# Moving the low weight parts of the expert products to GpSimd, and feeding VectorE's one-hot operations from PSUM

### Which function is being tuned?

```python
def peer_ffn(h, wq, sub_keys, u_tab, v_tab):
    ...                                    # top 16 of 128 x 128 experts per head, 8 heads
    idx = (e1 * PEER_N_KEYS + e2).reshape(n_blk, PEER_TOK_BLOCK, n_sel)
    gate = jax.nn.softmax(cv, axis=-1).reshape(n_blk, PEER_TOK_BLOCK, n_sel)
    ...
    act = jax.nn.gelu(jnp.einsum('td,ted->te', hh, u_tab[ii]).astype(f32), approximate=False)
    return jnp.einsum('te,ted->td', gg * act, v_tab[ii].astype(f32)).astype(hh.dtype)
```

### What was edited?

GpSimd's loop over the groups of a layer is extended up to the main loop, and VectorE's low parts in the woven loop and in the 18 tiles behind it are taken out. ScalarE copies the turned selection in two operations instead of one: the weights to other banks of PSUM, the column indices to SBUF. The row indices are read where TensorE left them in PSUM. The column one-hot becomes a three-operand operation (tensor, scalar per partition, tensor), its weight being a PSUM column repeated along the row.

```diff
-        selT = part(26624, 3, T)
+        col2 = part(26624, T)
...
+        w_sel = bank[:, 2:4, 0:P]
...
             with pool.Fori(0, DEPTH) as l:
                 for s in range(1, SLOTS):
                     low_part(l * GROUPS, s)
-                with pool.Fori(1, G_AHEAD + PURE + 1) as g:
+                with pool.Fori(1, G_MAIN) as g:
                     for s in range(SLOTS):
                         low_part(l * GROUPS + g, s)
...
-                    act.activation(selT[:, :, t * P:(t + 1) * P],
-                                   bank[:, t, 0:3 * P].rearrange("p (a t) -> p a t", a=3),
-                                   ACT.Copy).then_inc(sem("sel_turned_out"), 1)
+                    act.activation(w_sel[:, t, :], bank[:, t, 2 * P:3 * P], ACT.Copy)
+                    act.activation(col2[:, t * P:(t + 1) * P], bank[:, t, P:2 * P], ACT.Copy
+                                   ).then_inc(sem("sel_turned_out"), 1)
...
                     dve.tensor_tensor(one1[:, parity], bc(iota_f[:, :], 1, BATCH),
-                                      bc(selT[:, 0, bass.ds(j * BATCH, BATCH)], 2, P), ALU.is_equal)
+                                      bc(bank[:, bass.ds(i, 1), j * BATCH:(j + 1) * BATCH].rearrange("p a t -> p (a t)"), 2, P),
+                                      ALU.is_equal)
                     for t in range(BATCH):
-                        at = bass.ds(j * BATCH + t, 1)
-                        ins = dve.tensor_scalar(one2[:, parity, t, :], iota_f[:, :], selT[:, 1, at], selT[:, 2, at],
-                                                ALU.is_equal, ALU.mult)
+                        at = bass.ds(i * P + j * BATCH + t, 1)
+                        ins = dve.scalar_tensor_tensor(one2[:, parity, t, :], iota_f[:, :], col2[:, at],
+                                                       w_sel[:, bass.ds(i, 1), j * BATCH + t:j * BATCH + t + 1].rearrange("p a t -> p (a t)").to_broadcast([P, P]), ALU.is_equal, ALU.mult)
...
                         for j in batches_of(q):
-                            one_hots(i * (BATCHES // MIXED) + j, j % 2)
-                        low_part(G_AHEAD + PURE + 1 + q // SLOTS + i * (WOVEN // SLOTS), q % SLOTS)
+                            one_hots(i, j, j % 2)
...
-                for g in range(G_AHEAD + PURE + 1 + MIXED * WOVEN // SLOTS, G_MAIN):
-                    for s in range(SLOTS):
-                        low_part(g, s)
```

More of the change, by code:

```diff
@@ L1565, in _, with one_hots @@
                                               bc(gsum[:, side], 2, TOPK), ALU.mult).then_inc(sem("selected"), 1)
-                def one_hots(j, parity):
-                    dve.wait_ge(sem("spread"), l * BATCHES + j + 1)
+                def one_hots(i, j, parity):
+                    dve.wait_ge(sem("spread"), l * BATCHES + i * (BATCHES // MIXED) + j + 1)
                     dve.tensor_tensor(one1[:, parity], bc(iota_f[:, :], 1, BATCH),
-                                      bc(selT[:, 0, bass.ds(j * BATCH, BATCH)], 2, P), ALU.is_equal)
+                                      bc(bank[:, bass.ds(i, 1), j * BATCH:(j + 1) * BATCH].rearrange("p a t -> p (a t)"), 2, P),
+                                      ALU.is_equal)
                     for t in range(BATCH):
-                        at = bass.ds(j * BATCH + t, 1)
-                        ins = dve.tensor_scalar(one2[:, parity, t, :], iota_f[:, :], selT[:, 1, at], selT[:, 2, at],
-                                                ALU.is_equal, ALU.mult)
+                        at = bass.ds(i * P + j * BATCH + t, 1)
+                        ins = dve.scalar_tensor_tensor(one2[:, parity, t, :], iota_f[:, :], col2[:, at],
+                                                       w_sel[:, bass.ds(i, 1), j * BATCH + t:j * BATCH + t + 1].rearrange("p a t -> p (a t)").to_broadcast([P, P]), ALU.is_equal, ALU.mult)
                     ins.then_inc(sem("hot_ready"), 1)
```

### What does the profiler show before the change?

How to read it: one execution, slowest core, us unless ns; L and a number is a source line. 1 busy time by engine, 2 the same in 40 slices (tenths; PEclk the granted TensorE clock), 3 DMA queues, 4 the chain that set the end, 5 groups by cost and what they waited for, 6 DMA issues and landing times.

```text
span 2601.4 us, 50026 instructions
## 1 busy us (share of the span) xinstructions
PE 2513.5 (97%) x17674; PEld 2355.9 (91%) x17674; DVE 1667.6 (64%) x2952; ACT 1312.4 (50%) x2016; POOL 878.5 (34%) x349
## 2 busy tenths in 40 slices
PE   7999998999999999999989999989999999999998
PEld 6999998999999999888879999989999999988887
DVE  8455721599895555777684565326998945557776
ACT  4575444455444444555545754444554444445554
POOL 5865765595000000000067667657940000000000
PEclk8999999999999999999989999999999999999999
DMA  5543453455665766777545334434555666667775
GB/s 192 177 132 120 156 176 125 135 169 195 219 218 195 230 201 219 246 241 240 189 157 170 130 131 162 146 130 153 177 196 203 233 202 217 203 221 242 240 241 168
DMA packets 187146, 487.73 MB, mean 187 GB/s; under 512 B 14464, under 2 KB 81024, under 8 KB 182400
## 3 DMA queue, kind: packets, MB, share of 16 engines
q1 hardware_dynamic: 180384, 444.83, 52.2%
q10 hardware_dynamic: 6624, 41.16, 4.1%
HBM read 451.34 MB, written 34.60 MB: 187 GB/s over the span
## 4 chain that ended last, share of the span: by engine, by line
PE 83%; DVE 8%; issue 4%; ACT 3%; POOL 2%; DVEq 0%; ACTq 0%; DMA 0%; POOLq 0%
PE banks L777 27%; PE banks L439 15%; PE banks L441 15%; PE banks L440 15%; PE banks L754 4%; POOL w_lo L377 2%; PE banks L589 1%; DVE arena L1464 1%; ACT w_hi L808 1%; PE banks L702 1%; PE banks L673 1%; PE banks L654 1%; PE banks L412 0%; DVE arena L1399 0%; DVE arena L1296 0%
## 5 line engine op out<-in xcount | busy, mean ns | idle before, releaser
L377 POOL TENSOR_TENSOR w_lo<-ring,w_hi 128x1024 fp32r<-128x1024 f32 x345 | 878.2, 2560 | 1710.8 <-ACT w_hi L808 1710.6
L808 ACT ACTIVATE w_hi<-ring 128x1024 fp32r<-128x1024 f32 x777 | 817.8, 1055 | 407.3 <-PE banks L777 330.4
L439 PE MATMUL banks<-h_r,w_hi 128*128 128x256 f32 x3408 | 984.9, 289 | 35.9 <-DVE h_r L1269 32.8
L441 PE MATMUL banks<-h_r,w_lo 128*128 128x256 f32 x3408 | 970.6, 285 | 0.0
L440 PE MATMUL banks<-h_r,w_hi 128*128 128x256 f32 x3408 | 970.5, 285 | 0.0
L439 PEld LDWEIGHTS banks<-h_r,w_hi 128*128 128x128 f32 x3408 | 659.5, 194 | 45.4 <-DVE h_r L1269 36.5
L440 PEld LDWEIGHTS banks<-h_r,w_hi 128*128 128x128 f32 x3408 | 660.4, 194 | 3.0 <-issue 0.5
L441 PEld LDWEIGHTS banks<-h_r,w_lo 128*128 128x128 f32 x3408 | 659.6, 194 | 0.0
L1582 DVE TENSOR_TENSOR w_lo<-ring,w_hi 128x1024 fp32r<-128x1024 f32 x432 | 526.6, 1219 | 79.6 <-ACT w_hi L808 79.6
L777 PE MATMUL banks<-w_hi,o_r 128*128 128x512 f32 x2048 | 558.9, 390 | 0.0
L777 PEld LDWEIGHTS banks<-w_hi,o_r 128*128 128x128 f32 x2048 | 380.5, 188 | 75.3
(11 more groups left out here) (242 smaller groups left out, 2469.0 us busy)
## 6 DMA issues: line engine op xcount, KB each, us to landing
ring<-in_stream SPq DMA_DIRECT2D x780, 512.0 KB, 3.3
gates_dram<-o_f ACTq DMA_DIRECT2D x32, 1024.0 KB, 4.8
o_f<-gates_dram SPq DMA_DIRECT2D x32, 1024.0 KB, 7.3
arena<-in_mem ACTq DMA_DIRECT2D x2, 1024.0 KB, 9.4
arena<-in_keys ACTq DMA_DIRECT2D x2, 1024.0 KB, 4.8
arena<-in_c_decay ACTq DMA_DIRECT2D x2, 768.0 KB, 5.0
x<-in_x SPq DMA_DIRECT2D x4, 256.0 KB, 4.0
out_dram<-arena SPq DMA_DIRECT2D x4, 256.0 KB, 2.6
```

The source lines that it names most:

```text
L377: pool.tensor_tensor(w_lo[:, s, :], ring[:, s, :], w_hi[:, s, :], ALU.subtract).then_inc(sem(f"low{s}"), 1)
L439: pe.matmul(out, lhs[0], rhs[0], start=first, stop=False)
L441: return pe.matmul(out, lhs[1], rhs[0], start=False, stop=last)
L808: act.activation(w_hi[:, s, :], ring[:, s, :], ACT.Copy).then_inc(sem(f"high{s}"), 1)
```

### How fast was the old version?

| quantity | before |
|---|---|
| median of 3 runs | 2603.16 us (2602.86 to 2604.34) |
| the profiled execution's own time | 2603.22 us |
| span of the profile | 2601.4 us |
| TensorE busy | 2513.5 us (97%) |
| VectorE busy | 1667.6 us (64%) |
| ScalarE busy | 1312.4 us (50%) |
| GpSimd busy | 878.5 us (34%) |
| VectorE low parts, L1582 | 432, mean 1219 ns |
| GpSimd low parts, L377 | 345, mean 2560 ns |
| column one-hots, L1575 | 512, mean 342 ns |

### What did the forecast say?

TensorE was taken to bound the kernel where the change acts, so only its idle gaps could be won: 0.41 and 1.68 us, 2.1 us in each of two layers, 4.2 us, to 2599.0 us; 8 in 10 within 2594.0 to 2604.5.

### Faster or slower?

Run time stayed within half a per cent, down by 0.19%.

The changed kernel took 2598.37 us (median of 16 runs, 2596.46 to 2604.54), the kernel before 2603.56 us in the same comparison. The ratio is 0.9981, with a 95% interval of 0.9974 to 0.9988: about 5 us, 0.19%, faster.

What follows compares the result with a forecast made beforehand.

Steps and rivals of the forecast that it cites:

- TensorE bounds the stage: From 622 to 850 us TensorE is busy 225.00 of 228 us at full clock; only its 3 us idle per layer can be won.
- VectorE's load is worth nothing in itself: Taking low parts of about 1.2 us from VectorE, busy 177.13 of 228 us, frees an engine that has room already.
- 58 low parts a layer: Low parts of about 1.2 us each that the forecast counted as taken from VectorE per layer.
- the gap at the second pass: TensorE's 1.68 us idle, while VectorE goes round its loop (2.93 us of issue) after late low parts, should go.
- the gap at the first start: TensorE's 0.41 us idle, with the row one-hot (2.88 us against 0.69) behind GpSimd's low part, goes with a PSUM operand.
- The sum: Both gaps closed: 2.1 us in each of two layers, 4.2 us, to 2599.0 us.
- The prediction's chances: Whole kernel: faster by over 0.2% 0.34, within 0.2% 0.55, slower by over 0.2% 0.11.
- GpSimd keeps up: GpSimd needs at worst 2.93 us per low part, against TensorE's 4.4 us per woven tile and 2.87 us behind the loop.
- The way to slower: Three-operand one-hot still waits for GpSimd's low parts: 1.2 us more for some 56 tiles, about 2670 us; slower by over 0.2%: 0.11.

### Why was the prediction right?

The main cause of the measured 5 us is that TensorE's two short gaps in each layer's woven loop, both ended by VectorE's one-hots, are closed. The woven stage, from the turn (transpose) of the selection's second half to the zeroing of the banks behind the last one-hot product, fell from 178.00 to 175.39 us in each layer, 2.61 us twice; the remainder of the profile took 2245.4 us before and 2245.7 us after.

- **That TensorE bounds the stage and VectorE's load is worth nothing in itself.** Right. 133 us of busy time left VectorE, and between 626 and 800 us it waits for TensorE instead, 57.3 us. (The prediction counted 58 low parts a layer as moved; they are 56, and its sum doesn't use them.) With the low parts kept on VectorE, but the operands in PSUM and the two passes written out, the kernel took 2597.78 us, no more than the 2598.37 us of the full change, and the stage of layer 2 was 175.40 us long.
- **That the gap at the second pass, 1.68 us, comes from VectorE going round its loop behind its last low part, and would go.** Right. With the two passes written out alone, low parts and operands untouched, the stage fell by 1.94 us a layer and the kernel took 2600.57 us (ratio 0.9986, 0.9976 to 0.9995). The full change removes the low part in front of the turn instead: VectorE's sequencer takes the branch at 700.7 us and not at 708.9, and the first operands of the second pass are made from 703.67 us on, for a product at 712.88. The turn was also shorter, which the prediction didn't have: from the branch to the next record 0.3 us passed in the changed kernel (700.7 to 701.0) and 3.6 us before (708.9 to 712.5). With 3.6 us too VectorE would have been ready, by estimate from these rows, before 708, well ahead of the product at 712.88, so the gain doesn't hang on it. Why the turn was short stays open: with the low parts moved and both one-hots on SBUF it was 0.3 us too, with the row index from PSUM besides it was 2.8 us. The Trainium skill, "Runtime: NRT & Kernel Launch" under "Instruction fetch mechanics", says that a taken branch to a target outside the instructions at hand forces a fetch before execution goes on. The gap of 2.93 us of issue, absent once the loop is written out, agrees; that it is a fetch, as the Trainium skill would have it, no run here shows, and the same turn took 0.3 us in the changed kernel.
- **That the gap at the first start, 0.41 us, comes from the row one-hot behind GpSimd's low part, and goes with an operand in PSUM.** Right. With the PSUM operands alone the row one-hot took 689 ns at most, where two had taken 2876 ns and more, and the stage fell by 0.61 us a layer. The kernel's time, 2602.55 us (ratio 0.9998, 0.9988 to 1.0008), can't show so little.
- **The sum, 2.1 us a layer, 4.2 us in all, 2599.0 us.** This is the step that was off, in size: it was 2.61 us a layer, 5.2 us in all. The two gaps were taken at their idle time, 0.41 and 1.68 us, and each cost about 0.2 us more (0.61 and 1.94). A matmul of a steady stream is 283 ns long and follows the last by 120 ns, so when the stream stops, some 160 ns of what the profile calls busy are already lost; and the first block behind the gap at the second pass takes 1.16 us, without a gap 1.05. For the larger gap 1.68 + 0.16 + 0.11 = 1.95, against 1.94 measured. The smaller comes to 0.68 that way, 0.07 more than the measured 0.61. The prediction's chances had a border at a gain of 0.2%; the measured 0.19%, with an interval of 0.12 to 0.26%, lies on it, so on which side it fell is luck.
- **That GpSimd keeps up.** Right, and with more room than was allowed: between 622 and 850 us its low parts took 2369 to 2446 ns, and it stood idle for 83.7 us waiting for ScalarE's high parts. The 2.93 us that the prediction took as the worst were the mean of 22 low parts of the kernel before, and single ones of these took up to 4.52 us.
- **The way to slower: the three-operand operation still waits for GpSimd, about 2670 us.** It didn't happen: all 512 took 334 to 348 ns. But the hazard is real in the other forms. With the low parts moved and both one-hots on SBUF operands the kernel took 2656.55 us, with the row index from PSUM and the column form unchanged 2636.72 us; 72 and 74 of the 512 column one-hots took over 1 us. They cost 53 and 33 us, less than the 70 us that stand behind the prediction's 2670. So the operands in PSUM win only 0.61 us a layer, and they are what keeps the move of the low parts from costing 53 us.

The Trainium skill, "SBUF — State Buffer" under "Who interferes with whom", states that a VectorE instruction with two SBUF inputs contends with a GpSimd instruction that reads SBUF, that one in a two-port mode, which a scalar operation may enter, contends with GpSimd too, that whoever issues first holds the ports for its whole instruction, and that a VectorE instruction with at most one SBUF input outside those modes doesn't contend. The traces agree in each form: up to 2876 ns for the row one-hot with two SBUF tensors and 690 with one, up to 2544 ns for the scalar form on SBUF, 348 for the three-operand form with one SBUF tensor and an SBUF scalar. That the scalar form ran in a two-port mode no run here shows.

### What carries over to other kernels?

Where one engine is busy all the time but for a few gaps, look for what ended each gap, and ask for the least that closes it: here one loop written out and the one-hots' operands in PSUM did what moving 112 low parts did. Put nothing that waits for a late event right in front of a loop's turn, for then the turn's time, 3.6 us here, is on the path. Before work is given to GpSimd beside a stream of VectorE operations, see which inputs those read: with two tensors in SBUF, or as a scalar operation in SBUF, each may wait out a whole GpSimd instruction; with one tensor in PSUM none did.

### What was not expected of the hardware?

- A wait for GpSimd falls on the operation that comes next when the low part begins, and nearly always that was the column one-hot: between 626 and 800 us its mean rose from 342 to 636 ns with the low parts moved and all operands in SBUF, that of the row one-hot only from 689 to 718 ns. GpSimd's low parts were somewhat longer there too: a median of 2547 ns (2329 to 2821) from 622 to 830 us, against 2407 ns (2369 to 2446) from 622 to 850 us in the changed kernel.
- The same turn of VectorE's loop took 3.6 us from the branch to the next record in the kernel before, 3.7 us with the operands in PSUM and the low parts kept, 2.8 us with the low parts moved and the row index alone in PSUM, and 0.3 us with the low parts moved in the two other cases, operands all in SBUF or as in the full change.
- A gap costs TensorE about 0.2 us more than the idle time ahead of the matmul says: 0.41 us of idle were worth 0.61, and 1.68 were worth 1.94.
- Gaps of 1.6 to 1.8 us left TensorE's granted clock at 1.00 for the stretch; after 2.61, 3.82 and 4.50 us it fell to the lower of its two levels, 1.2 GHz, for some microseconds (0.72 as the mean of a stretch of 12 us), and matmuls of 128x256 then followed each other by 0.21 us in place of 0.12.
